# Moving a TensorE transpose one weight unit later in a mixture-of-experts pass

### Which function is being tuned?

```python
def clamped_swiglu_expert(xb, w1, b1, w2, b2):
    hgu = xb @ w1 + b1                      # (128, 1024) @ (1024, 2048)
    g, u = jnp.split(hgu, 2, axis=-1)
    g = jnp.minimum(g, SWIGLU_LIMIT)
    u = jnp.clip(u, -SWIGLU_LIMIT, SWIGLU_LIMIT)
    return ((u + 1.0) * (g * jax.nn.sigmoid(SWIGLU_ALPHA * g))) @ w2 + b2
```

### What does the change do?

The loop over units runs the transpose of half 1 after unit 9 instead of after unit 8. Nothing else is altered: the other engines keep their order, and the waits are the same. Where the transpose stands is also where TensorE waits for `u_sb`.

```diff
                     if v == 5:
                         hidden_transpose(0)
                     if v == 7:
                         x_transpose(p + 1, 0)
-                    if v == 8:
+                    if v == 9:
                         hidden_transpose(1)
```

### What did one profiled run look like?

One profiled execution on the slowest core, in us unless ns is written; L12 is line 12 of the kernel. 1 busy time (PEld: TensorE's weight loads), 2 busy tenths in 40 slices (PEclk: granted clock), 3 DMA queues, 4 the chain that ended last, 5 costly groups with the idle time before them and its releaser, 6 DMA issues.

```text
span 2744.7 us, 33115 instructions
## 1 busy us (share of the span) xinstructions
PE 2383.9 (87%) x10108; PEld 1837.3 (67%) x10109; DVE 1835.3 (67%) x1557; ACT 1225.5 (45%) x1121; POOL 748.2 (27%) x428
## 2 busy tenths in 40 slices
PE   6888787965898989999899899889989989999971
PEld 3564556761687768787688678767877767788861
DVE  4543314552768786867866876788678687766695
ACT  2343312122544554545544554555455454544452
POOL 1000000015323342322422432243234232422242
PEclk8999998955899999999999999999999999999995
DMA  8212232263768796967976976898689697866697
GB/s 266 85 38 81 81 100 66 87 242 112 233 221 290 245 338 220 304 210 239 352 225 219 301 263 222 285 312 282 222 274 312 224 335 248 278 223 217 222 327 264
DMA packets 315612, 621.65 MB, mean 226 GB/s; under 512 B 25862, under 2 KB 37126, under 8 KB 315578
## 3 DMA queue, kind: packets, MB, share of 16 engines
q1 hardware_dynamic: 295978, 562.37, 58.1%
q0 software_dynamic: 17280, 54.61, 10.0%
q10 hardware_dynamic: 2320, 4.21, 0.4%
HBM read 576.38 MB, written 44.75 MB: 226 GB/s over the span
## 4 chain that ended last, share of the span: by engine, by line
PE 65%; DVE 13%; issue 8%; DMA 5%; ACT 5%; POOL 2%; ACTq 1%; SPq 0%; DVEq 0%; POOLq 0%
PE bank L1860 15%; PE bank L1862 15%; PE bank L1861 15%; DVE wlo L1475 4%; PE bank L1632 4%; PE bank L1633 4%; PE bank L1634 3%; DVE u_sb L1533 3%; PE bank L1604 3%; DMA rawB<-in_expert_w_dram 2%; PE bank L1872 2%; ACT whi L1013 1%; POOL slot_d L685 1%; PE bank L1841 1%; PE bank L1789 1%
## 5 line engine op out<-in xcount | busy, mean ns | idle before, releaser
L1860 PE MATMUL bank<-whi,xTh 128*128 128x512 f32 x1632 | 653.2, 400 | 51.1 <-POOL wlo L697 42.5
L1862 PE MATMUL bank<-whi,xTl 128*128 128x512 f32 x1632 | 650.2, 398 | 0.0
L1861 PE MATMUL bank<-wlo,xTh 128*128 128x512 f32 x1632 | 648.2, 397 | 0.0
L1475 DVE TENSOR_TENSOR wlo<-rawA,whi 128x2048 fp32r<-128x2048 f32 x213 | 485.7, 2287 | 183.5 <-ACT whi L1013 183.2
L1013 ACT ACTIVATE whi<-rawA 128x2048 fp32r<-128x2048 f32 x213 | 405.9, 1913 | 315.3 <-PE bank L1862 229.7
L1013 ACT ACTIVATE whi<-rawB 128x2048 fp32r<-128x2048 f32 x210 | 398.3, 1913 | 276.2 <-PE bank L1862 194.8
L697 POOL TENSOR_TENSOR wlo<-rawB,whi 128x2048 fp32r<-128x2048 f32 x70 | 322.1, 4602 | 615.3 <-ACT whi L1013 614.9
L1475 DVE TENSOR_TENSOR wlo<-rawB,whi 128x2048 fp32r<-128x2048 f32 x140 | 318.8, 2288 | 169.2 <-ACT whi L1013 169.0
L1860 PEld LDWEIGHTS bank<-whi,xTh 128*128 128x128 f32 x1632 | 309.8, 190 | 134.7 <-POOL wlo L697 50.3
L1860 PE MATMUL bank<-whi,HTh 128*128 128x512 f32 x816 | 338.0, 414 | 35.5 <-DVE HTl L1543 35.5
L1861 PEld LDWEIGHTS bank<-wlo,xTh 128*128 128x128 f32 x1632 | 309.8, 190 | 72.3
(11 more groups left out here) (251 smaller groups left out, 2635.2 us busy)
## 6 DMA issues: line engine op xcount, KB each, us to landing
rawA<-in_expert_w_dram SPq DMA_DIRECT2D x213, 1024.0 KB, 8.5
rawB<-in_expert_w_dram SPq DMA_DIRECT2D x213, 1024.0 KB, 10.3
b1s<-in_expert_b_dram SPq DMA_DIRECT2D x142, 256.0 KB, 4.8
rawA<-in_w_ada_dram SPq DMA_DIRECT2D x24, 1024.0 KB, 5.5
h_d<-T SPq DMA_DIRECT2D x9, 512.0 KB, 2.9
rawA<-in_w_in_dram SPq DMA_DIRECT2D x8, 512.0 KB, 6.2
rawA<-in_w_out_dram SPq DMA_DIRECT2D x4, 1024.0 KB, 5.9
T<-in_x_dram SPq DMA_DIRECT2D x16, 256.0 KB, 2.9
```

Of the source, the lines that this page charges most:

```text
L1475: V.tensor_tensor(unit_lo(v), (rawA if v % 6 < 3 else rawB)[:, v % 3, :], unit_hi(v).bitcast(f32), ALU.subtract).then_inc(e_lo, 1)
L1860: mm(dst, ah[:, blk, k0 + k, :], wh, start=k0 + k == 0, stop=False)
L1861: mm(dst, ah[:, blk, k0 + k, :], wl, start=False, stop=False)
L1862: last = mm(dst, al[:, blk, k0 + k, :], wh, start=False, stop=end and k == KU - 1)
```

### What were the times without the change?

| quantity | value |
|---|---|
| median of the timed runs | 2746.78 us |
| span of the profiled execution | 2744.7 us |
| mean granted TensorE clock | 0.928 |
| TensorE matmul busy | 2383.9 us (87%) |
| VectorE busy / ScalarE busy / GpSimd busy | 67% / 45% / 27% |
| TensorE waiting for `wlo` of GpSimd, passes only | 42.5 us in 18 waits |
| TensorE waiting for `u_sb` (transposes of both halves) | 54.3 us in 33 waits |
| TensorE waiting for `HTl` | 35.5 us in 18 waits |

### Did it help?

The kernel now needs 1.1% more time.

The changed kernel takes 2776.35 us (four runs, 2774.77 to 2777.0) against 2745.28 us (four runs): 31 us more, a ratio of 1.0113 with a 95% interval of 1.01 to 1.0125. The forecast was 2749 us, with a range from 2728 to 2770. A wait or a length given for a kind of pass is from the trace of one execution.

What follows compares the result with a forecast made beforehand. TensorE was taken to bound two-block passes, and a chain TensorE, VectorE, ScalarE, TensorE the one-block passes. Terms: +19 us (two-block) - 17 us (one-block) = +2 us, giving 2749 us, range 2728 to 2770.

Steps and rivals of the forecast that it cites:

- 19 us lost in the two-block passes: Two-block passes, before unit 10: exposed way through HTh and HTl, about 1.1 us left per pass, 19 us in 17 passes.
- 17 us gained in the one-block passes: One-block passes, units 8 to 10: u_sb wait covered, new wait before unit 10; 1.0 us gained per pass, 17 passes.
- half of 1.03: Two-block pass: the second block's transposes cover half of 1.03 us (eight transposes beyond the first's) of the 2.1 us way.
- 1.0 us gained per one-block pass: One-block pass: 0.3 us gained by exchanged waits, plus slow matmuls moving to unit 10 or often vanishing; 1.0 us taken.
- a slow stretch that was to vanish often: Matmuls behind the old wait take 0.63 us instead of 0.40, costing some 2.2 us; may move to unit 10 or vanish.
- The exchange of waits: One-block pass: unit 9's matmuls cover the 2.22 us u_sb wait; a new wait of about 1.9 us precedes unit 10.
- ScalarE's late conversion of unit 12: Two-block pass: unit 12's conversion comes later but keeps some 11 us of matmuls ahead of it; no loss counted.
- The rival named in the forecast: Slow stretch vanishes in nearly all one-block passes: 2.5 us each (-42 us) against +19, 2724 us; faster by over 0.2%: 0.33.

### Why was the prediction wrong?

The forecast was +2 us: 19 us lost in the two-block passes, 17 us gained in the one-block passes, 2749 us in all and at most 2770. The time rose by 31 us, to 2776 us.

**The main cause, foreseen and made slightly too small: in two-block passes TensorE now waits for `HTl` ahead of unit 10.** In a two-block pass TensorE never waited for `u_sb` after unit 8, so the transposes of half 1 gained nothing by going later; but nothing stood between them and unit 10, which reads what they begin. From the first transpose to the first matmul of unit 10 the trace has 2.10 us (transposes of a block, `HTh`, `HTl`), as forecast, where the following matmul used to come after 0.79 us. That is 1.31 us per pass and 20.8 of the 28 us between the profiled spans. The forecast had 1.1 us. By its words (2.1 us less half of 1.03) that should have been 1.6; 1.1 comes out only when the whole 1.03 us of the transposes is taken off, and what they took before the next matmul was 0.79. It also counted 17 such passes, which are 16. With the transposes between the two blocks of unit 9 in two-block passes, and the one-block passes as in the kernel before, the kernel took 2746.4 us against 2746.6 and the two-block pass 69.9 us instead of 71.2: 2.7 us of matmuls cover the way. The later release of a weight buffer is not the cause: in the kernel before, ScalarE's next conversion made 5 us late in two-block passes cost nothing (2745.5 us against 2746.6).

**The step that failed: 1.0 us gained per one-block pass**, 0.3 us from a shorter wait and 0.7 us from a slow stretch that was to vanish often. Measured is 0.39 us lost, on average over 18 passes. The exchange of waits was as forecast only where another one-block pass followed: 2.01 us of waiting for `u_sb` became 1.77 us for `HTl`. Four things worked against it.

- The slow stretch did not vanish, it followed the gap. Before, with a one-block pass next, TensorE's granted clock is at 0.5 (1.2 GHz) mostly in unit 9, behind the idle time before the transposes (2.7 us per pass); after the change hardly in unit 9, but in unit 8 (1.7 us) and unit 10 (1.3 us), each behind idle time ahead of it. With a one-block pass next, slow matmuls cost 1.55 us in units 8 and 9 before, and 1.50 us in units 8 to 10 after. In unit 5, which the change does not touch, they cost 0.3 us before and 1.1 us after; a shorter wait for `u_sb` behind that unit gave the 0.8 us back. Filling the gaps ahead of units 8 and 10 of the changed kernel with six unused matmuls each removed all half-clock time from units 8 to 11; a pass took 44.1 us instead of 45.4 with a one-block pass next, and the same 47.3 us with a two-block pass next. The Trainium skill, "TensorE: Matmul & The Clock Gate", section "HAM oscillation — how this bites in real kernels", describes a kernel whose bursts of matmuls start cold after each DMA wait of some 3 to 5 us. The trace agrees in kind, at shorter waits for VectorE: 0.50 behind a 1.90 us gap, 1.00 behind a 0.41 us gap.
- Where a two-block pass follows, the wait to be removed was smaller than in the pass that the forecast read: 1.29 us on average, replaced by 1.79 us. The forecast took one pass (2.22 us) for all.
- VectorE works in fixed order, so the late `HTl` also delayed the remainder of the next pass's first block. TensorE's second transposes then waited for it, 5.1 us in 7 waits that did not exist. The forecast followed ScalarE's late conversion of unit 12 and stopped there. With this remainder moved ahead of unit 12's, the changed kernel took 2764.5 us (20.9 over the kernel before, instead of 31.1), and the one-block passes were at their old 46.0 us.
- In three one-block passes behind another one-block pass GpSimd's remainder of unit 5 came 1.35 us later, and TensorE's wait for it rose from 1.4 to 2.7 us: 42.5 us in all before, 46.4 us in the change. With VectorE's order changed as in the point above it was 42.4 us again, so this too hangs on what VectorE does at the end of a pass. By which way is not shown.

Together, the passes followed by a one-block pass did gain 0.36 us each, and those followed by a two-block pass lost 0.98 us each.

**The rival named in the forecast**, that the slow stretch vanishes nearly everywhere for 2724 us, fell with the first point: 2.6 us at half clock are left in units 8 to 11 of a one-block pass, where the kernel before has 3.0.

**What stays open.** The change in two-block passes alone cost 14.8 us and in one-block passes alone 3.4 us, together 18, not 31. Most of this is in the traces as one-block passes of 45.80, 46.27 and 46.43 us (two-block part alone, one-block part alone, both) against 46.04, though in the first of these their code is unchanged. The half-clock stretches fall at other places in each kernel, 4.6 us per one-block pass before, 5.5 in the change, and also 5.5 with the two-block part alone. In four passes of that kernel the stretch fell into unit 8, ahead of the wait for `u_sb`, instead of unit 9 behind it: in one of them the wait was 1.02 us instead of 2.20, and each pass was 1.5 to 1.6 us shorter. So the low cost of the two-block part alone is in part luck, and 16 times 1.3 us is the better figure for it. What sets where a stretch falls no run shows. The wait for `xTl` also depends on both parts: 5.1 us in 7 waits with both, 2.4 us in 3 with the one-block part alone. The two-block share is settled by several runs; the one-block share is known only to within about 0.3 us a pass, and how much of it belongs to the `xTl` wait, how much to GpSimd's and how much to the slow stretches was not separated further.

### What carries over to other kernels?

Before moving an operation behind a wait, follow its product to the first reader and leave enough work in between. Here half a unit, 2.7 us of matmuls, hid a chain of 2.1 us; with no matmuls in between, 1.3 us per pass stayed open, in passes that had had no wait to remove. Read each kind of pass by itself, and more than one of each, before multiplying one pass's wait. In an engine with fixed order look also at the next operation behind the delayed one and at who waits for it.

### What did the runs show of the hardware that was not expected?

Behind a gap of 1.9 us ahead of unit 10 stood a half-clock stretch, though the engine had worked through unit 9 just before. With six matmuls in each gap ahead of units 8 and 10 (1.6 us busy, 0.4 us idle left) the clock stayed at 1.00 there, at a profit: 9 us less for work that nobody reads. Slow matmuls ahead of a wait cost nothing, as the wait shrank by as much, so the time at half clock in a trace is not a price: the kernel with the change in two-block passes alone had 5.5 us of it per one-block pass against 4.6, and its one-block passes were 0.24 us shorter.
